# Position rows of a token tile loaded ahead of its tokens, and in one DMA

## The diff under test

The rows of tile i are loaded by one DMA (two rows, each broadcast to 64 partitions) instead of two. Its issue now precedes that of the tile's tokens, and it waits only for the add of tile i - 2, which read the same `prow` buffer; the issue of the tokens waits for the store and the scaling of tile i - 2, as before. The count that VectorE waits for is adapted.

```diff
+            def load_pos(i):
+                b = i % 2
+                if i >= 3:
+                    sp.wait_ge(pos_added, i - 2)
+                src = io["pos_row"][2 * (i - 1):2 * i, :].unsqueeze(1).broadcast_to([2, GRID_W, 512])
+                sp.dma_start(prow[:, b, :], src).then_inc(pos_loaded[b], 16)
+
             def load_x(i):
                 b = i % 2
+                if i:
+                    load_pos(i)
                 if i >= 2:
                     sp.wait_ge(xs_stored[b], 16 * (i // 2))
                     sp.wait_ge(xn_done, i - 1)
-                if i == 0:
-                    sp.dma_start(xin[:, b, :], x_ctx).then_inc(x_loaded[b], 16)
-                    return
-                sp.dma_start(xin[:, b, :], x_lat[P * (i - 1):P * i, :]).then_inc(x_loaded[b], 16)
-                for n in range(2):
-                    r = 2 * (i - 1) + n
-                    src = io["pos_row"][r:r + 1, :].broadcast_to([GRID_W, 512])
-                    sp.dma_start(prow[GRID_W * n:GRID_W * n + GRID_W, b, :], src).then_inc(pos_loaded[b], 16)
+                src = x_lat[P * (i - 1):P * i, :] if i else x_ctx
+                sp.dma_start(xin[:, b, :], src).then_inc(x_loaded[b], 16)
...
-                dve.wait_ge(pos_loaded[b], 32 * ((i + 1) // 2))
+                dve.wait_ge(pos_loaded[b], 16 * ((i + 1) // 2))
```

## What the kernel has to compute

```python
def grid_position_embedding(n_tokens, dim):
    row = jnp.repeat(jnp.arange(rows), GRID_W)      # GRID_W = 64
    col = jnp.tile(jnp.arange(GRID_W), rows)
    ...
    return concatenate([sin(er), cos(er), sin(ec), cos(ec)], axis=-1)

xs = x_sample + grid_position_embedding(2048, 1024)[None]
# then, with weights shared by both groups:
h = rms_norm(x, norm_mix_g) * (1 + sc_a) + sh_a
proj = h @ w_in          # pooling heads, z, convolution input, dt
x += g_a * (mixer(proj) @ w_out)
x += g_m * expert_choice_ffn(rms_norm(x) ...)      # 16 experts
```

## Where the time went without the edit

| | us |
|---|---|
| time, median of 3 runs | 2333.86 |
| span of the profiled execution | 2329.0 |
| its own TensorE busy time | 2192.9 (94%) |
| VectorE busy | 1349.8 (58%) |
| ScalarE busy | 999.1 (43%) |

### Profiler output for the unedited kernel

How to read it: one execution, slowest core, us unless ns; L and a number is a source line. 1 busy time by engine, 2 the same in 40 slices (tenths; PEclk the granted TensorE clock), 3 DMA queues, 4 the chain that set the end, 5 groups by cost and what they waited for, 6 DMA issues and landing times.

```text
span 2329.0 us, 39650 instructions
## 1 busy us (share of the span) xinstructions
PE 2192.9 (94%) x15713; PEld 2030.1 (87%) x15713; DVE 1349.8 (58%) x2084; ACT 999.1 (43%) x1727; POOL 195.8 (8%) x276
## 2 busy tenths in 40 slices
PE   3899999996699999879999999999999999999996
PEld 2878888885488888768999999999999999999995
DVE  2656543406577777585565556555655565566575
ACT  3642222224355555314444344434444444444554
POOL 0100000000011111020000000000000000000112
PEclk8899999998799999989999999999999999999998
DMA  8533443137434444225665656666666665666785
GB/s 291 175 130 126 138 147 129 57 116 228 128 100 150 150 146 128 90 67 187 191 208 169 191 189 207 175 186 189 209 179 182 189 212 174 186 190 215 230 306 192
DMA packets 320350, 398.69 MB, mean 171 GB/s; under 512 B 11631, under 2 KB 273279, under 8 KB 318207
## 3 DMA queue, kind: packets, MB, share of 16 engines
q1 hardware_dynamic: 288990, 287.21, 38.8%
q0 software_dynamic: 24912, 97.53, 13.6%
q10 hardware_dynamic: 6352, 12.65, 1.5%
HBM read 320.22 MB, written 77.14 MB: 171 GB/s over the span
## 4 chain that ended last, share of the span: by engine, by line
PE 51%; ACT 2%; DVE 1%; issue 1%; DMA 0%; POOL 0%; ACTq 0%; DVEq 0%; POOLq 0%
PE experts_ps_r L2442 48%; PE experts_ps_x L2422 1%; PE experts_ps_o L2432 1%; ACT experts_whi L2517 1%; PE experts_ps_i L2347 0%; ACT experts_junk L2551 0%; DMA experts_xg<-normed,experts_idx 0%; DVE experts_wlo L2676 0%; DVE kept_raw L2788 0%; DVE experts_hid L2852 0%; DVE experts_onehot L2687 0%; DVE experts_xg L2797 0%; DVE experts_xg L2788 0%; ACT experts_sg L2612 0%; ACT experts_xhi L2598 0%
## 5 line engine op out<-in xcount | busy, mean ns | idle before, releaser
L2676 DVE TENSOR_TENSOR experts_wlo<-kept_raw,experts_whi 128x2048 fp32r<-128x2048 f32 x192 | 439.9, 2292 | 390.9 <-ACT experts_whi L2517 390.9
L2442 PE MATMUL experts_ps_r<-experts_xhi,experts_whi 128*128 128x272 f32 x2048 | 604.0, 295 | 4.9 <-DVE experts_xlo L2736 2.6
L2442 PE MATMUL experts_ps_r<-experts_xhi,experts_wlo 128*128 128x272 f32 x2048 | 594.7, 290 | 0.0
L2442 PE MATMUL experts_ps_r<-experts_xlo,experts_whi 128*128 128x272 f32 x2048 | 591.4, 289 | 0.0
L2442 PEld LDWEIGHTS experts_ps_r<-experts_xhi,experts_whi 128*128 128x128 f32 x2048 | 387.6, 189 | 5.6 <-DVE experts_xlo L2736 2.9
L2442 PEld LDWEIGHTS experts_ps_r<-experts_xlo,experts_whi 128*128 128x128 f32 x2048 | 388.3, 190 | 0.0
L2442 PEld LDWEIGHTS experts_ps_r<-experts_xhi,experts_wlo 128*128 128x128 f32 x2048 | 386.9, 189 | 0.0
L2517 ACT ACTIVATE experts_whi<-kept_raw 128x2048 fp32r<-128x2048 f32 x192 | 366.1, 1907 | 4.8 <-PEq L1824 4.8
L2442 PE MATMUL experts_ps_r<-experts_hhi,experts_whi 128*128 128x272 f32 x1024 | 301.6, 294 | 2.1 <-DVE experts_hlo L2855 1.9
L2442 PE MATMUL experts_ps_r<-experts_hhi,experts_wlo 128*128 128x272 f32 x1024 | 296.5, 290 | 0.0
L2442 PE MATMUL experts_ps_r<-experts_hlo,experts_whi 128*128 128x272 f32 x1024 | 294.9, 288 | 0.0
(11 more groups left out here) (491 smaller groups left out, 3213.4 us busy)
## 6 DMA issues: line engine op xcount, KB each, us to landing
kept_raw<-in_w_gate SPq DMA_DIRECT2D x64, 1024.0 KB, 5.3
kept_raw<-in_w_up SPq DMA_DIRECT2D x64, 1024.0 KB, 5.4
kept_raw<-in_w_down SPq DMA_DIRECT2D x64, 1024.0 KB, 5.3
shared_whalf<-in_w_ada SPq DMA_DIRECT2D x16, 1024.0 KB, 5.1
ssd_mz<-mixed SPq DMA_DIRECT2D x17, 768.0 KB, 7.8
mixed<-front_acc POOLq DMA_DIRECT2D x9, 1024.0 KB, 4.2
resid<-early_xin POOLq DMA_DIRECT2D x17, 512.0 KB, 3.4
ssd_xs<-resid SPq DMA_DIRECT2D x17, 512.0 KB, 4.0
```

The costliest lines, as they stand in the source:

```text
L2442: mm = pe.matmul(dst, w[:, c % RING, kk, cols], r[:, kk, :], start=(kk == 0 and q == 0), stop=(kk == KD - 1 and q == 2))
L2676: dve.tensor_tensor(wlo[:, c % RING, :, :], raw[:, c % RAW, :, :], whi[:, c % RING, :, :].bitcast(F32), ALU.subtract).then_inc(wlo_done, 1)
```

## Measured

Change in run time: +1.1%.

The kernel became slower: 2360.10 us (median of 4 runs, 2359.6 to 2361.04) against 2334.36 us for the kernel before (median of 4, 2332.12 to 2335.43). The ratio is 1.011, with a 95% interval of 1.0097 to 1.0123; the difference is 25.7 us. The profiled execution of the kernel before was a little shorter than its timed ones (a span of 2329.0 us, with the time some 2 us above the span in the other runs), so the two traces differ by 28.7 us where the medians differ by 25.7.

What follows compares the result with a forecast made beforehand. TensorE was taken to bound the kernel; the terms summed to 7.8 us at most, and with some lost to the next waits the forecast was 6 us, or 2328 us, between 2322.5 and 2333.

Steps and rivals of the forecast that it cites:

- The prediction's sum: First 150 us: gains from three TensorE idle times, the clock behind two of them and the prologue, 7.8 us at most.
- Its way to a slower kernel: Earlier row loads share SyncE's queue and transfer engines; tokens land 1 us later per place, clock stays low: 2336 us.
- the prologue: Tile 3's add at 38.82 us waited for rows, and the modulation follows that tile on ScalarE: 1 us gained.
- TensorE's three idle times: Before 98.76, 121.76 and 130.98 us: 4.01 shrinks by 2.2, 1.18 goes, 1.47 shrinks by 0.5 to 1 us.
- The mechanism that was predicted: With rows in place beforehand, VectorE's add starts as the tokens land, about 2.2 us earlier; 6 us forecast overall.
- TensorE's idle time before the transposes at 98.76 us: Idle time of 4.01 us in TensorE shrinks by 2.2 to about 1.8 us.
- the low clock behind it: After the 4.01 us idle time, the low clock cost near 3 us; 1.2 us counted back.
- the low clock behind the second idle time: After the 1.18 us idle time before 121.76 us, the low clock cost 1.5 us; 1.5 counted back.
- the second place: Before 121.76 us on TensorE: the idle time of 1.18 us goes, and 1.5 us of low clock comes back.
- The idle time of 1.47 us: TensorE's idle time before 130.98 us shrinks by 0.5 to 1 us, counted as 0.7.
- later stretches shift as a whole and give nothing back: After the first 150 us TensorE is fully busy, so later stretches neither add to nor reduce the gain.

## Afterwards

### Why the prediction was wrong

The main cause of the loss is the form of the one DMA, not its place. Its source is 2 grid rows, each repeated for 64 partitions, and the transfer ran on 2 of the 16 transfer engines: in stretches where the other engines had nothing left, the DMA share was 12.9 to 13.1% (2.06 to 2.1 engines) at 49 GB/s. The shortest proof is in four runs, with the rows ahead of the tokens in each:

| load of a tile's two rows, ahead of the tokens | us | against the kernel before beside it | transfer engines busy when it is alone |
|---|---|---|---|
| one DMA, 2 rows repeated 64 times (the change) | 2360.10 | +25.7 | 2.1 |
| one DMA, 4 rows repeated 32 times | 2342.56 | +10.3 | 4.2 |
| one DMA, 16 rows repeated 8 times | 2328.42 | -3.9 | 13.4 |
| two DMAs, 1 row repeated 64 times each | 2329.04 | -3.2 | not read |

The same DMA of 2 rows in the old place, behind the tokens, took 2380.0 us. The kernel before took 2334.36 us beside the first line and 2332.28 us beside the others. Twice the engines took away 15.4 of the 28.9 us between the first and the last line. That one address is read 64 times is not the cause: the last line does that too.

This agrees with the Trainium skill, "DMA: Bandwidth & Descriptors", section "Why a DMA increments its semaphore by 16 and not by 1": the number of engines is the largest one up to 16 that divides the slowest dimension, other than 1, of both access patterns. The traces here show it for 2 (2.06 engines busy) and for 4 (4.2).

Point by point:

- **What the one DMA costs: the step that failed.** The prediction's sum has no term for the rows being one DMA instead of two: that part of the change was put at nothing, without a reason. Its way to a slower kernel looked only at where the load stood and at the transfer engines it shares with stores and weights, with 1 us per place, 2336 us in all and a chance of 0.04 for slower. It never asked over how many engines the one DMA is divided. The rows themselves are early enough: in the kernel after, by the profile, the add never waited for them. But every other load, and every store, has a share on the two engines that the rows occupy for about 5.3 us (128 KB at 24.5 GB/s), and it has not landed before that share has: of the 144 packets of one store, the last 18 went out between rows, while the other 14 engines did nothing. Tokens issued behind a load of rows took 6.6 to 9.9 us to land in three cases at 95, 111 and 122 us, and 3.8 us at 109.79, where no load of rows had just been issued; stores of tiles took 6.5 us (median) in place of 3.4.
- **In the prologue (up to the first product with `w_in`) this was worth 15.5 us**, where the prediction had expected to gain 1. The weight blocks issued at the start land up to 34.2 us after their issue, and behind them work queues up on the two engines; issuing one load of rows took 13.88 us there, and tokens landed up to 21.8 us after their issue (10.5 before). The held issue is not needed for the loss: with the one DMA behind the tokens no issue of rows took over 1.01 us, and the first product came just as late (75.44 us). Tile 3's add came at 53.24 in place of 38.82 us, and with it ScalarE's copies of the modulation at 56.00 in place of 41.58. The other 14.2 us (up to the last tile's transposes, 29.7 in all) came between the chunks of products: TensorE's three idle times there grew from 4.01, 1.18 and 1.47 to 5.41, 4.17 and 6.17 us (9.1 in all), two of 1.30 and 0.57 us were new, and the clock was low behind them (0.85 in 118 to 134 us, 0.87 in 158 to 180). With the load on four engines the prologue still lost 8.0 us, but the stretch behind it only 1.8 of these 14.2.
- **The mechanism that was predicted is real, but small.** With the rows ahead in two DMAs the kernel took 2329.04 us, 3.2 us less than the kernel before beside it (the interval of the ratio, 0.9976 to 0.9995, leaves 1.2 to 5.6), not 6. In the trace of one execution of it, the shortest (2324.11 us), the terms of the prediction's sum were these. TensorE's idle time before the transposes at 98.76 us went from 4.01 to 2.04 us (1.8 predicted), the low clock behind it cost 1.3 us less (1.2 predicted; the stretch from these transposes to the next tile's went from 10.74 to 9.48 us), and the low clock behind the second idle time was gone (from transposes to transposes 6.72 became 5.13 us, 1.5 predicted, 1.6 measured); that idle time itself only went from 1.18 to 0.85. The prologue gave 1.8 us (1 predicted). Which term gives what is not stable: in the kernel with 16 rows, whose profiled execution was at its median, the prologue gave 1.0, the idle time of 4.01 us became 1.98 and the clock behind it stayed full, worth 2.8 us, but the idle time of 1.18 us grew to 2.59 and the low clock behind it stayed (6.71 us); 3.7 us in all by the last tile's transposes. The prologue, the first idle time and the clock behind it are borne out by both; what was counted for the second place is not.
- **What was over-counted is what came next.** The idle time of 1.47 us was to shrink by 0.5 to 1 and grew to 2.59: TensorE arrived sooner, and VectorE's own order, from the late tile's add to the start of the low part that the product needs, still took 11.4 us (11.8 before). Behind the longer idle time the clock was lower, 0.83 in place of 1.00 in that stretch; the 16 products that follow took 5.3 us (124.79 to 130.09) instead of 3.7 (130.98 to 134.71). So of the 7.8 us summed, the trace of the kernel with two DMAs shows 4.6 by the last tile's transposes, and the medians show 3.2.
- **That later stretches shift as a whole and give nothing back held, nearly**: of the 29.7 us that the changed kernel was behind at the last tile's transposes, 28.7 us were left at the end of the span.
- The new place hid a part of what the merged form costs: in the old place the kernel with the same DMA took 2380.0 us, 47.7 more than the kernel before beside it, and the add waited 73.9 us in all for the rows themselves.

### What to carry to other kernels

Before merging DMAs, look at the outermost dimension of the new source and destination: merging two loads of 64 partitions into one whose source begins with a dimension of 2 put the work on two of 16 transfer engines. A table that holds each row 8 times, so that the outermost dimension is 16, kept the one DMA without the loss. A narrow DMA is not only slow itself; it delays every wide one that shares its engines, so the wait shows up at a transfer that was not changed.

### What the runs showed of the hardware beyond that

- One transfer engine moved about 25 GB/s of these 2 KB rows, whether 2 of them worked (49 GB/s together) or 4 (99).
- The issuing engine is held too: while the weight blocks issued at the start were in flight, the issue of the second load of rows took 13.88 us with 2 engines, 11.51 us with 4 and 5.64 us with 16, against 0.52 to 0.79 us after the first 60 us. Everything behind it in SyncE's order waits.
- The trace gives no time to landing for a DMA that ran on fewer than 16 engines (2 or 4 here), so the row that would have shown the cause is blank; the share of DMA busy time in a quiet stretch shows it instead.
- TensorE's clock need not be low at the end of an idle time; it can fall some time later. With two DMAs ahead, the products after the 2.59 us of idle time began at full clock, 0.23 us apart and 0.40 long (granted 0.96 in 124.8 to 126.2 us), and went on, without further idle time, 0.43 us apart and 0.63 long (0.50 in 126.3 to 129.5); the third row below is the seventh product. In the kernel before, the transposes were slow at once after 1.18 us of idle time (1.88 us for eight), and here after 0.85 us they were not (1.09). The timeline of TensorE in that kernel:

```profile
125.05 0.40 PE L521 MATMUL front_ps<-front_hlo,front_dtw 128*32 128x512 f32 x1
125.29 0.39 PE L521 MATMUL front_ps<-front_hhi,front_dtw 128*32 128x512 f32 x1
...
126.31 0.63 PE L521 MATMUL front_ps<-front_hhi,front_dtw 128*32 128x512 f32 x1
126.73 0.63 PE L521 MATMUL front_ps<-front_hlo,front_dtw 128*32 128x512 f32 x1
```

The length of the idle time alone does not decide it: after 2.04 us of idle time that kernel's clock fell to 0.50 about 1 us later, and after 1.98 us at the same place the kernel with a source of 16 rows kept the full clock for the 7.9 us until the next transposes. What does was not tried.
